# Gate products, prompt compression and first output units moved to other places in an attention step

## The edit

The query norm starts inside the last pass of the key stage, with three buffers instead of four. Query units follow the key units; gate products and the compression of the prompt's rows come behind the query units. The copies and stores of keys and values are issued between the casts of the first query units. Gates are completed by VectorE after the queries and written by SyncE. GpSimd splits two z granules before and two after it stages the sample. The output projection runs units 0 and 1 by turns in quarters; the first rows of x load into tables of the attention stage (`kcT`, `vcN`), earlier and without a wait for the gates.

```diff
                     for w in (w_hi, w_lo))
-    hnf_b = [big[:, a:a + 2 * NT].rearrange("p (k t) -> p k t", t=NT) for a in (HEADS, *range(HEADS + 4 * NT, HEADS + 10 * NT, 2 * NT))]
+    hnf_b = [big[:, a:a + 2 * NT].rearrange("p (k t) -> p k t", t=NT) for a in range(HEADS + 4 * NT, HEADS + 10 * NT, 2 * NT)]
     gd = kro[:, 0, :]
...
-    OUT_ORDER = [(0, 0), (1, 0), (0, 1), (1, 1)] + [(u, half) for u in range(2, 8) for half in range(2)]
+    OUT_ORDER = [(u, q) for q in range(4) for u in range(2)] + [(u, q) for u in range(2, 8) for q in range(4)]
+    x_first = [a[:].rearrange("p b c -> p (b c)")[:, 0:2 * NT].rearrange("p (k t) -> p k t", t=NT) for a in (kcT, vcN)]
...
         zload(0, 5)
+        sp.wait_ge(gd_out, 1)
+        sp.dma_start(gates_dram, gd[0:GATES]).then_inc(gates_out, 16)
         sp.wait_ge(gates_out, 16)
...
-        def out_load(i, n, first):
-            x1 = x1_dram.rearrange("p (k t) -> p k t", k=KT)
-            if first and n == 2:
+        def out_load(n):
+            if n == 0:
+                sp.wait_ge(split_out, G_OUT + WS * GPS)
+            elif n == 1:
+                sp.wait_ge(t_full, (B - 1) * NTU + NTU - 1)
+            elif n >= WS:
+                sp.wait_ge(split_out, G_OUT + GPS * (n + 1))
+            u, q = OUT_ORDER[n]
+            sp.dma_start(slot[n % WS], w_out_b[0, q * D // 4:(q + 1) * D // 4, u * UNIT:(u + 1) * UNIT]
+                         .rearrange("(k p) c -> p k c", p=P)).then_inc(w_full[n % WS], 16)
+        x1 = x1_dram.rearrange("p (k t) -> p k t", k=KT)
+        for n in range(32):
+            out_load(n)
+            if n == 3:
+                sp.wait_ge(st_sample, 3 * B)
+                for u in range(2):
+                    sp.dma_start(x_first[u], x1[:, 2 * u:2 * u + 2]).then_inc(x1_back, 16)
+            if n == 5:
                 sp.wait_ge(m_free, B * NMU + 1)
...
                 sp.dma_start(xT[:, 4:KT], x1[:, 4:KT]).then_inc(x1_back, 16)
-            if first and n == 3:
-                sp.wait_ge(ots_out, 3)
-                sp.dma_start(xT[:, 0:4], x1[:, 0:4]).then_inc(x1_back, 16)
...
-            for n in range(8):
-                out_load(i, n, i == 0)
         sp.wait_ge(wcopy, 16 * B)
...
-        rests(0, U_QUERY)
+        rests(0, U_OUT)
         pool.wait_ge(wg_out, 1)
         nc.gpsimd.tensor_tensor(wg_lo, wgt, as_f32(wg_hi), ALU.subtract).then_inc(wg_out, 1)
-        rests(U_QUERY, U_OUT)
...
         def step(i, more):
+            pool.wait_ge(pv_out, 1)
             pool.wait_ge(m_full, i * NMU + 1)
...
-        for n in range(HS):
-            zsplit(0, n)
+        pool.wait_ge(g_full, 1)
+        zsplit(0, 0)
+        zsplit(0, 1)
         pool.wait_ge(rope_out, 15)
         pool.wait_ge(vts_out, 2)
-        pool.wait_ge(pv_out, 1)
-        pool.wait_ge(gd_out, 1)
-        pool.wait_ge(gates_out, 16)
+        pool.wait_ge(kv_store, 16 * 12)
         pool.wait_ge(x1_store, 16)
         stage_sample(0)
+        zsplit(0, 2)
+        zsplit(0, 3)
         with pool.Fori(0, B - 1) as i:
...
                     turn_v(i * 2, raw, 0)
-        turn_v(5, sq, 1)
-        pe.wait_ge(hv_out, 6)
+        for i in range(2):
+            for n in range(8):
+                u, half = n // 2, n % 2
+                if half == 0:
+                    pe.wait_ge(sqr_out, i * 4 + 6 + u + 1)
+                if i == 0 and n == 2:
+                    pe.wait_ge(vt_out, 3 + 18)
+                half_unit(i * 32 + (U_QUERY + n) * HALF, 2 * (u % 2), half, NORM_B if u == 0 else 0,
+                          (lambda: head_sums(i * 4 + 6 + u - 1)) if half == 0 and u >= 1 else None)
+                if i == 0 and n == 1:
+                    turn_v(5, sq, 1)
+            head_sums(i * 4 + 6 + 3)
         pe.wait_ge(wg_out, 2)
         for kt in range(KT):
-            if kt % GK == 0:
-                pe.wait_ge(hn_out, PIECES * (NORM_B - 1) + kt // GK + 1)
-            last = products(ps[0:GATES, 4, 0:NT], (wg_hi[:, kt, :], wg_lo[:, kt, :]), (hn_hi[:, kt, :], hn_lo[:, kt, :]),
-                            kt == 0, kt == KT - 1)
+            last = products(ps[0:GATES, 2, 0:NT], (wg_hi[:, kt, :], wg_lo[:, kt, :]),
+                            (hn_hi[:, kt, :], hn_lo[:, kt, :]), kt == 0, kt == KT - 1)
         last.then_inc(g_full, 1)
...
         pe.wait_ge(kt_out, 3 + 9)
-        pe.wait_ge(vt_out, 3 + 18)
         for c, src in ((0, kto), (1, vto)):
...
         last.then_inc(pc_full, 1)
-        pe.wait_ge(ge_out, 1)
-        with pe.Fori(0, 2) as i:
-            for n in range(8):
-                u, half = n // 2, n % 2
-                if half == 0:
-                    pe.wait_ge(sqr_out, i * 4 + 6 + u + 1)
-                half_unit(i * 32 + (U_QUERY + n) * HALF, 2 * (u % 2), half, NORM_B if u == 0 else 0,
-                          (lambda: head_sums(i * 4 + 6 + u - 1)) if half == 0 and u >= 1 else None)
-            head_sums(i * 4 + 6 + 3)
         pe.wait_ge(pc_out, 2)
...
                     pe.wait_ge(ze_out, i * 3 + (1 if u == 2 else 0) + 1)
+                if part == 8:
+                    pe.wait_ge(ge_out, 1)
                 split_wait(i * ZG + (G_Z + part))
...
-        for n, (u, half) in enumerate(OUT_ORDER):
-            if half == 0 and u >= 2:
+        def quarter(n):
+            u, q = OUT_ORDER[n]
+            for g in range(GPS):
+                split_wait(G_OUT + n * GPS + g)
+                if u == 0:
+                    pe.wait_ge(hn_out, PIECES * (GATED - 1) + GPS * q + g + 1)
+                for t in range(2):
+                    for k in range(GK):
+                        kt = (q * GPS + g) * GK + k
+                        last = products(ps[:, 2 * (u % 2) + t, 0:NT], granule(n * GPS + g, k, slice(t * P, (t + 1) * P)),
+                                        (hn_hi[:, kt, :], hn_lo[:, kt, :]), kt == 0, kt == KT - 1)
+                last.then_inc(w_used, 1)
+        for n, (u, q) in enumerate(OUT_ORDER):
+            if u >= 2 and q == 0:
                 pe.wait_ge(x2_out, u - 1)
-            if n == 3:
+            quarter(n)
+            if u == 2 and q == 0:
                 pe.wait_ge(ots_out, 3)
-            half_unit(G_OUT + n * HALF, 2 * (u % 2), half, GATED if u == 0 else 0,
-                      (lambda: turn(u - 1)) if n == 4 or half == 0 and u > 2 else (lambda: turn(0)) if n == 3 else None)
+                turn(0)
+            if u == 2 and q == 1:
+                turn(1)
+            if u > 2 and q == 0:
+                turn(u - 1)
         turn(7)
...
-        def scale_rows(n, gcol, buf):
+        def scale_rows(n, gcol, buf, beside=lambda q: None):
...
             for q in range(PIECES + 2):
+                beside(q)
                 if q >= 2:
...
                 head_norm(i * 2 + gp, vecT[:, bass.ds(i + 96, 1)], [(kro[:, 2 * gp:2 * gp + 2, :], lambda a: a)], before)
-            v_rows(i, 0)
-        dve.wait_ge(rope_out, 7)
-        scale_rows(NORM_B, 2 * KT, hnf_b)
+            if i == 2:
+                dve.wait_ge(rope_out, 7)
+                scale_rows(NORM_B, 2 * KT, hnf_b, lambda q: v_rows(2, 0) if q == 4 else None)
+            else:
+                v_rows(i, 0)
         v_rows(2, 1)
-        dve.wait_ge(pc_full, 1)
-        v.tensor_copy(pcK.rearrange("p g n -> p (g n)"), ps[:, 6, 0:G * PBK]).then_inc(pc_out, 1)
-        v.tensor_copy(pcvT[:].rearrange("p g n -> p (g n)"), ps[:, 7, 0:G * PBK]).then_inc(pc_out, 1)
-        dve.wait_ge(ge_out, 1)
-        v.tensor_scalar(gd[0:GATES], gd[0:GATES], 1.0, None, ALU.add).then_inc(gd_out, 1)
...
         link.leave(2)
-        dve.wait_ge(pv_full, 1)
-        v.tensor_copy(pcV.rearrange("p g d -> p (g d)")[0:PBK], ps[0:PBK, 6, :]).then_inc(pv_out, 1)
-        dve.wait_ge(gates_out, 16)
+        dve.wait_ge(ge_out, 1)
+        v.tensor_scalar(gd[0:GATES], gd[0:GATES], 1.0, None, ALU.add).then_inc(gd_out, 1)
         dve.wait_ge(kv_store, 16 * 12)
...
         groups = slice(0, 4), slice(4, 14), slice(14, 16)
-        for heads in groups[:2]:
-            gate(0, heads)
+        gate(0, groups[0])
         rest_prompt(0)
-        rest_prompt(1)
         dve.wait_ge(os_full, 1)
...
         rest_sample(0)
+        rest_prompt(1)
         rest_sample(1)
+        gate(0, groups[1])
         gates(2, groups[1])
-        for q in range(2, 7):
+        for q in range(2, 6):
             rest_prompt(q)
...
         gate_denominator(B - 1, 2)
+        rest_prompt(6)
+        rest_sample(6)
         win_end(B - 1)
...
         rest_sample(7)
-        dve.wait_ge(x1_back, 32)
+        dve.wait_ge(x1_back, 48)
         for u in range(8):
-            dve.wait_ge(w_used, HS + G_OUT + HALF * (3 if u == 0 else 2 * u + 2))
+            dve.wait_ge(w_used, HS + G_OUT + (14 if u == 0 else 2 * HALF * (u + 1)))
             if u >= 2:
                 dve.wait_ge(y_full, u - 1)
-            v.tensor_tensor(xst[u % 2], xT[:, 2 * u:2 * u + 2, :], ps[:, 2 * (u % 2):2 * (u % 2) + 2, 0:NT], ALU.add).then_inc(x2_out, 1)
```

(70 more changed lines are left out.)

## The program it belongs to

```
x  = x + short_conv(rms_norm(x))                      # layer 0
kv = rms_norm(x, g_kv) @ w_kv                         # keys (norm, rope) and values, 3 branches
compressed = sum over blocks of 64 rows of w_cmp * kv
u  = rms_norm(x, g_b) @ w_qz                          # layer 1, 2048 rows by 8240 columns
q  = rope(rms_norm(u[:, :2048] per head))
z  = silu(u[:, 2048:8192]);  gate = sigmoid(u[:, 8192:])       # 48 gates
o  = attention over compressed, selected and window keys       # 3 branches
y  = x + (o * z * gate).sum(branches) @ w_out_b
```

## Where the time went without the edit

| what | value |
|---|---|
| median of 3 | 1810.17 us (1808.09 to 1810.51) |
| profiled execution | 1808.77 us, span 1806.7 us |
| TensorE matmul busy | 1729.3 us (96%) |
| GpSimd, VectorE, ScalarE busy | 1149.1, 889.0, 687.5 us |
| granted TensorE clock, mean | 0.986 |
| HBM read, written | 375.46 MB, 25.90 MB |

### One profiled run, no edit

The page is one execution under the profiler, slowest core; times in us unless marked ns, Lnnn a source line. Parts: engine busy times, 40 slices in busy tenths (PEclk is TensorE's granted clock), DMA queues, the critical chain, the costliest instruction groups (busy, mean ns, idle before and its releaser), DMA issues.

```text
span 1806.7 us, 41589 instructions
## 1 busy us (share of the span) xinstructions
PE 1729.3 (96%) x14518; PEld 1619.8 (90%) x14518; DVE 889.0 (49%) x1145; ACT 687.5 (38%) x1308; POOL 1149.1 (64%) x990
## 2 busy tenths in 40 slices
PE   8899999999999989999899799999999999998898
PEld 7899999999999989999799688889898888888898
DVE  4841421431242126365468855666647667665500
ACT  5433333333343334444444333434343343334333
POOL 4576666666666656777377656575666657665575
PEclk9999999999999999999899899999999999999899
DMA  7588878878887446656464576868767786776453
GB/s 217 156 272 252 255 256 267 257 251 263 260 267 257 152 137 212 220 169 227 148 187 136 179 225 208 252 211 250 216 212 237 216 250 207 249 220 192 130 173 100
DMA packets 275295, 386.06 MB, mean 214 GB/s; under 512 B 18759, under 2 KB 210652, under 8 KB 274652
## 3 DMA queue, kind: packets, MB, share of 16 engines
q1 hardware_dynamic: 268634, 372.90, 65.9%
q10 hardware_dynamic: 6564, 12.01, 2.0%
HBM read 375.46 MB, written 25.90 MB: 222 GB/s over the span
## 4 chain that ended last, share of the span: by engine, by line
PE 44%; POOL 27%; issue 25%; DVE 2%; POOLq 1%; ACT 0%; DMA 0%; DVEq 0%; SPq 0%; ACTq 0%
PE ps L670 38%; POOL w_lo L605 27%; PE ps L674 6%; POOLq L604 1%; DVE big L1350 0%; ACT wring L1877 0%; DVE big L1414 0%; POOLq L616 0%; DMA big<-in_w_qz 0%; DVE big L1412 0%; DVE big L1359 0%; DVE big L1351 0%; DVE big L1348 0%; DVE big L1356 0%; DVE big L1355 0%
## 5 line engine op out<-in xcount | busy, mean ns | idle before, releaser
L605 POOL TENSOR_TENSOR w_lo<-wring,w_hi 128x512 fp32r<-128x512 f32 x672 | 912.3, 1364 | 411.4 <-ACT w_hi L1662 346.0
L670 PE MATMUL ps<-hn_hi,w_hi 128*128 128x320 f32 x2960 | 948.5, 320 | 38.7 <-POOL w_lo L605 14.6
L670 PE MATMUL ps<-hn_hi,w_lo 128*128 128x320 f32 x2960 | 920.5, 311 | 0.0
L670 PE MATMUL ps<-hn_lo,w_hi 128*128 128x320 f32 x2960 | 920.3, 311 | 0.0
L670 PEld LDWEIGHTS ps<-hn_hi,w_hi 128*128 128x128 f32 x2960 | 560.7, 189 | 67.5 <-issue 44.1
L670 PEld LDWEIGHTS ps<-hn_lo,w_hi 128*128 128x128 f32 x2960 | 561.1, 190 | 1.7 <-issue 0.2
L670 PEld LDWEIGHTS ps<-hn_hi,w_lo 128*128 128x128 f32 x2960 | 560.1, 189 | 0.5
L1662 ACT CAST w_hi<-wring 128x512 fp32r<-128x512 f32 x480 | 295.2, 619 | 527.5 <-PE ps L670 513.2
L611 POOL TENSOR_SCALAR w_hi<-wring 128x512 fp32r<-128x512 f32 x128 | 86.7, 677 | 138.8 <-PE ps L670 88.7
L670 PE MATMUL ps<-big 128*32 128x512 f32 (+7 forms) x1216 | 137.2, 372 | 17.0 <-POOL big L633 9.9
L318 ACT COPY big<-ps 128x512 f32<-128x512 f32 x160 | 86.8, 589 | 161.9 <-PE ps L674 160.5
(11 more groups left out here) (168 smaller groups left out, 1318.9 us busy)
## 6 DMA issues: line engine op xcount, KB each, us to landing
wring<-in_w_in_a SPq DMA_DIRECT2D x128, 512.0 KB, 4.0
big<-in_cache_kv SPq DMA_DIRECT2D x128, 512.0 KB, 5.8
wring<-in_cache_kv SPq DMA_DIRECT2D x192, 256.0 KB, 3.9
wring<-in_w_qz SPq DMA_DIRECT2D x128, 256.0 KB, 4.0
wring<-in_w_kv SPq DMA_DIRECT2D x48, 512.0 KB, 3.6
wring<-in_w_out_a SPq DMA_DIRECT2D x32, 512.0 KB, 3.6
wring<-in_w_qz SPq DMA_DIRECT2D x32, 512.0 KB, 4.0
wring<-in_state_win SPq DMA_DIRECT2D x64, 256.0 KB, 4.0
```

Of the source, the lines that this page charges most:

```text
L605: nc.gpsimd.tensor_tensor(w_lo[:, h], raw, as_f32(w_hi[:, h]), ALU.subtract).then_inc(split_out, 1)
L670: return nc.tensor.matmul(out, lhsT, rhs, start=start, stop=stop, **kw)
```

## Timing with the edit

Change in run time: -1.2%.

| | before | after |
|---|---|---|
| median | 1810.34 us (1808.09 to 1813.02, 4 runs) | 1790.05 us (1786.89 to 1790.95, 4 runs) |
| profiled execution, span | 1808.77, 1806.7 us | 1786.89, 1785.1 us |
| granted clock, mean | 0.986 | 0.989 |

The ratio is 0.9884 (95% interval 0.9866 to 0.9903): 20.3 us or 1.2% faster, where 30 had been forecast.

The account below looks back on a forecast made before the run. TensorE, busy 96% of the span, was taken to bound the kernel, so only its idle or slowed time at three borders could be won: -24.3 + 1.5 + 1.5 - 9 = -30.3, so 1780 us, range 1772 to 1790.

Parts of the forecast that it names:

- Keys to queries: Key stage to query stage: 20.5 us of TensorE's gap, 2.2 of slowed products and 1.57 of split-weight waits go; together 24.3.
- late squares: First query half: the stores now fall between ScalarE's casts, so 1.5 us of the gain is taken back.
- two groups of transposes: Key to query border: of the 22.2 us before the query products, about 1.7 us stay for these transposes.
- Queries to attention: Query stage to attention: gate products (7.1 us) and small ones (4.6) move here; attention starts 1.5 us later.
- key transposes: Query stage to attention: the last term of TensorE's new chain from the head sums, sized at 1.1 us.
- The clock behind that border: Query stage to attention: the clock was called perhaps low either way, with no size given.
- Output projection: Last stage: weight wait with clock loss (6.4), last piece (1), first piece (2.6), less 1 for load contention: 9 us gained.
- The weights' wait: Output projection: TensorE's 4.2 us wait for weights, whose loads stood behind the wait for the last gates, goes.
- The last gated piece: Output projection: TensorE's wait of about 1 us for this piece goes.
- A clock loss of 2.2 us: Output projection: about 2.2 us of lower clock after the wait for weights go with that wait.
- The first piece: Output projection: 2.6 us off TensorE's 6.4 us wait, a gate group and a subtraction fewer ahead of it.
- The strongest rival: First query half: ScalarE falls behind and starves every granule, attention starts late; some 35 us lost, 1815; slower has chance 0.02.

## Review

### Why the prediction had the direction right and the gain half as large again

**Main cause of the gain.** The query products start 0.6 us behind the key stage's transposes instead of 22.2 us. From those transposes to the last head sums TensorE takes 132.1 us instead of 151.8, 19.7 of the 21.6 us between the two profiled spans. With the norm alone put back behind the key stage the kernel took 1800.18 us and this stretch 141.6: about half of the gain is the gate products, small products and store issues that left the border, the other half the norm beside the last key unit.

**Keys to queries: right mechanism, 3 us too large.** 24.3 us less 1.5 for late squares was forecast, 19.7 measured. The step that failed is that the norm "fits beside the last key unit" at 1.8 us a piece. That duration was read where GpSimd stood almost still (2.2 us busy of the 17 from 871 to 888). In its new place GpSimd splits weights, a pair of VectorE's scalings takes up to 3.09 us instead of 1.00, and TensorE waits three times at the start of the queries, 0.41, 0.64 and 0.76 us: 1.8 of the 3.1. Another 0.5 is that the two groups of transposes and their waits take 2.2 us there, not 1.7. With GpSimd's subtractions taken out of 32 granules around this border the pair took 1.00 and TensorE waited for no piece, though 1.13 us for a subtraction that VectorE held up. The stretch took 128.8 us, 3.35 less, of which 1.6 is a higher clock behind the squares. The Trainium skill, "SBUF — State Buffer", section "Who interferes with whom", says that a VectorE instruction with two SBUF inputs and a GpSimd instruction that reads SBUF exclude each other from a shared pair of ports, and that the later one waits until the first is done. These traces agree: VectorE's reciprocal, which reads one tensor, takes 4.15 to 4.17 us everywhere, while its additions and products of two tensors of 128x640 mostly take 0.82 or 1.8 us.

**Late squares: the size was right.** 1.5 us were forecast; TensorE's wait for ScalarE's squares in the first query half was 1.9 us before and 3.6 after, 1.7 more. The cause given, stores among the casts, is only a part: moving either the 2 MB copy or the stores away brought the wait to 2.3 us and saved 1.3 us in the stretch, so it takes the two together to cost that 1.3.

**Queries to attention: the number fits by luck.** 1.5 us of later start were forecast; it is 1.44 (14.23 to 15.67 us from head sums to the first attention products). The forecast had TensorE's own row of gate products, small products and transposes end last. TensorE was in fact ready after 15.0 us and waited 0.71 more for GpSimd's copy of the query heads, behind VectorE's last norm and rope. In the four kernels with one part changed elsewhere the start came after 15.67 to 15.69 us too, with a wait of 0.40 to 1.29, so TensorE's row doesn't set it. VectorE was done 14.7 us after the head sums instead of 12.3: its last rope products took up to 1.79 us instead of 0.82, and the last pair 2.05 instead of 0.83, with two of GpSimd's z splits now beside them. Of these 2.4 us, 1.0 came back because a copy of compressed values, which had stood on VectorE behind the rope, is now ScalarE's. That reason is read from the traces and not tried. One term was also mis-sized and made good by others: key transposes and their wait took 2.6 us, not 1.1.

**The clock behind that border** was left open by the forecast. Before, the granted clock was 0.50 from 1030 to 1040 us, and the first z products came 0.27 us apart; after, they come 0.147 apart. The first 18 key products and 12 z products take 1.9 us less, and so the stretch from head sums to the output stage is 0.5 us shorter, not 1.5 longer. It isn't a steady gain: in the kernel with three more casts ahead, the same code up to the output stage, those 18 key products took 1.40 us as before, and not 0.87, and the stretch 645.0 us.

**Output projection: the largest miss, 2.6 us instead of 9.** With the change made in this part alone the kernel took 1808.23 us against 1811.11. The step that failed: the forecast struck out two waits, the weights' since the code no longer contained its reason and the last piece's without one, and did not look for what ends last in their place.
- The weights' wait of 4.2 us is gone, but ScalarE now stands ahead of granule 19 until the first unit is turned, and TensorE waits 2.2 us. With three more granules cast ahead, that wait was gone and the stage 2.2 us shorter in the one profile; the median of 1788.72 us isn't apart from 1790.05.
- The last gated piece was to cost nothing. It was waited for 0.99 us before and 2.07 after, with 0.65 us for an earlier piece. It comes 34.5 us behind the stage's opening transposes (1680.66 - 1646.21) instead of 31.5 (1696.80 - 1665.26). VectorE's subtractions come 1.9 us a piece from 1659.19 to 1666.77 (four pieces) against 0.81 before from 1677.17 to 1681.21 (five pieces). ScalarE's casts now lie between the pieces, so GpSimd works beside VectorE; before it was idle from 1672.5 to 1680.4. VectorE also starts on these pieces 1.1 us later, and gets 3.6 us back on the arithmetic behind them, as GpSimd rests beside the end of it (1675.6 to 1680.3). This reason is read from the two traces and not tried by a kernel in this stage.
- A clock loss of 2.2 us was to go with the weights' wait. The 2.19 us wait in its place left the clock at 1.00, but the 2.07 us wait for the last piece was followed by a lower one: the granted clock is 0.83 from 1680 to 1690 us, as it was from 1700 to 1710 before. Behind the first piece it is 0.76 for 7 us, where it had been 0.57.
- The first piece comes 6.86 us behind the opening transposes instead of 8.38, 1.5 us won of 2.6.

Sum of the changes in the four stretches: +1.1 - 19.7 - 0.5 - 2.6 = -21.7, against -21.6 of the spans (the terms are rounded). The median of 1790.05 us lies at the very edge of the range of 1772 to 1790. These stretches are those of the fastest execution, at 1786.89 us; where the clock behind the second border stays low, as it did before the change, about 1.9 us of the gain are missing. The strongest rival, ScalarE starving the first query half, did not come: its stores' issues take 0.4 to 0.7 us each between casts.

### What to carry to other kernels

When work of VectorE is moved beside work of GpSimd, price it by rows in which both ran, and where the kernel has none, allow for double on instructions that read two tensors in SBUF (0.82 to 1.8 us here), and up to three times on pairs of them (1.00 to 3.09). A wait that a change removes is worth only the distance to the next one to end there; follow each in-order engine of the new order to the place where it stands. Products that must be done somewhere go into a gap in which TensorE stands for a long chain of another engine: with 80 of them moved into one of 9.9 us, TensorE was ready 0.7 us later than before. But look at that chain again too: here it grew, and the next stage began 1.4 us later.

### What the runs showed of the hardware

VectorE's instructions on two SBUF tensors of 128x640 take 0.82 us, or mostly 1.8 us with GpSimd's subtractions beside them, while its reciprocal stays at 4.15; the prediction had not expected this. It goes the other way too: a GpSimd subtraction of 8 columns took mostly 0.20 to 0.24 us, and 4.42 in one place beside VectorE's norm.

The 32 products of 128x128 weights with 2 columns took 3.74 us after the change and 4.59 before, 0.12 to 0.14 us each, nearly as much as a product with 320 columns (0.147 us). Short waits were enough to lower the clock: behind the 3.60 us before 939.61 the next products came 0.27 us apart (1.2 GHz) until 943.2, where they had been 0.147 apart (2.4 GHz). The length of the wait alone doesn't decide it: behind 2.07 us before 1680.66 the products came 0.27 apart for 3.3 us, behind 2.19 us before 1695.83 they kept 0.147.
